# Convolution products of a hybrid decoder given in parts between the GLU groups

### Which function is being tuned?

```python
h = _rmsnorm(x, g_mix)
proj = h @ w_in
q, k, v, g, glu_in, q_xa, gate_logits = jnp.split(proj, SPLITS, axis=-1)
...
a, gt = jnp.split(glu_in, 2, axis=-1)
u = a * jax.nn.sigmoid(gt)
ext = jnp.concatenate([conv_buf.astype(u.dtype), u], axis=1)
y = lax.conv_general_dilated(ext, conv_w[:, None, :].astype(u.dtype), (1,), 'VALID',
                             dimension_numbers=('NWC', 'WIO', 'NWC'),
                             feature_group_count=D_CONV) + conv_b
y = _standardize(y) * ln_g.astype(jnp.float32) + ln_b.astype(jnp.float32)
y = jax.nn.silu(y).astype(glu_in.dtype) @ w_conv_out
```

### Which lines change?

- The convolution of a block is split in `conv_open` (the waits, the banks) and four `conv_part`s of 20 products. While a block ahead still has a GLU to give, its convolution is given in parts, one behind each of the four GLU groups; the waits stand behind the first group. The last convolutions of a tile are given whole.
- `AHEAD = (3, 2)`: tile 0 now gives GLU block 2 ahead of the loop and runs three blocks ahead, tile 1 two as before.
- SyncE stores `uc` before it waits for the buffer `up`; the copy of the samples' convolution state (`scs`) moves from the stage of tile 1 to near the end of that tile.
- GpSimd builds both tap matrices of tile 0 before it issues weight load 3, without the wait for `up`; those of tile 1 wait for the last residual row of tile 0 (`y`).
- On VectorE the samples' group-norm statistics `gns` go from behind the GLU product of block 3 to behind the convolution of block 0; four (not six) of the samples' convolution sums are done in tile 0. The samples' rotations, masks (`s_within`) and a bank are moved.

```diff
-SCONV_EARLY = {114 + 2 * i: i for i in range(6)}
+SCONV_EARLY = {117 + i: i for i in range(4)}
 SCONV_FIRST = len(SCONV_EARLY)
-SCONV_LATE = {0: (6,), 1: (7, 8), 2: (9, 10), 3: (11, 12), 4: (13, 14), 5: (15,)}
+SCONV_LATE = {0: (4, 5), 1: (6, 7), 2: (8, 9), 3: (10, 11), 4: (12, 13), 5: (14, 15)}
+AHEAD = (3, 2)
...
-            def glu_half(cc, hf):
+            def glu_half(cc, hf, between=None):
...
+                    if between is not None:
+                        if hf == 0 and name == "ga":
+                            conv_open(between)
+                        conv_part(between, 2 * hf + (name == "gg"))
...
-            def conv(cc):
-                a, us_ = Ab[cc % 2], up[(8 * u + cc) % 3]
+            def conv_open(cc):
+                us_ = up[(8 * u + cc) % 3]
                 pe.wait_ge(p_tap.s, p_tap.at(*P, "A", cc))
                 pe.wait_ge(upld[(8 * u + cc) % 3].s, upld[(8 * u + cc) % 3].at(u, cc))
...
                 for k in range(2):
                     b, s, v = bank(P + ("cv", cc, k), d_out, *P, "accQ", cc, k)
-                    bs.append(b)
                     if v:
                         pe.wait_ge(s, v)
+
+            def conv_part(cc, gb):
+                a, us_ = Ab[cc % 2], up[(8 * u + cc) % 3]
+                for m in range(MT):
+                    for k, j in ((0, 0), (1, 1), (0, 1), (1, 0)):
+                        rows, outs, g = slice(64 * k, 64 * k + 64), slice(64 * j, 64 * j + 64), 4 * j + gb
+                        ins = pe.matmul(PS[BANK[P + ("cv", cc, k)]][outs, gb * NP:(gb + 1) * NP], a[rows, g, m, :],
+                                        us_[rows, g, m:m + NP], start=m == 0, stop=m == MT - 1)
+                        if gb == 3 and m == MT - 1 and (k, j) == (0, 1):
+                            ins.then_inc(mm.s, mm.hit(*P, "cv", cc, 0))
+                if gb == 3:
+                    ins.then_inc(mm.s, mm.hit(*P, "cv", cc, 1))
+
+            def conv(cc):
+                conv_open(cc)
                 for gb in range(4):
...
+                    conv_part(cc, gb)
...
+                glu(2)
+            ahead = AHEAD[u]
             for cc in range(8):
-                if cc + 2 < 8:
-                    glu(cc + 2)
...
-                conv(cc)
+                if cc + ahead < 8:
+                    for hf in range(2):
+                        glu_half(cc + ahead, hf, cc)
+                else:
+                    conv(cc)
...
             for cc in range(8):
-                if cc + 2 < 8:
-                    gated(cc + 2)
...
+                if cc + AHEAD[u] < 8:
+                    gated(cc + AHEAD[u])
                 for gp in range(2):
                     key = P + ("cv", cc, gp)
...
-        tap_matrices(0, 1)
-        pool.wait_ge(upld[0].s, upld[0].at(0, 0))
-        loads(3)
...
             if not last:
+                loads(WP("dn", 3, 1) + 3)
                 pool.wait_ge(d_out.s, d_out.at("s", "yr", SCONV_FIRST - 1))
+                pool.wait_ge(d_out.s, d_out.at(*P, "y", NC - 1))
                 tap_matrices(1, 0)
-                loads(WP("dn", 3, 1) + 3)
                 tap_matrices(1, 1)
...
                 sp.wait_ge(d_out.s, d_out.at(*P, "ga", cc, 1))
+                sp.dma_start(out=scr_u[cc], in_=uc[cc % 2]).then_inc(ust[n % 2].s, ust[n % 2].hit(u, cc))
+                sp.wait_ge(ust[n % 2].s, ust[n % 2].at(u, cc))
                 if n >= 3:
                     pu, pc = divmod(n - 3, 8)
                     sp.wait_ge(mm.s, mm.at("p", pu, "cv", pc, 1))
                     if pu == 0:
                         sp.wait_ge(a_state.s, a_state.at("p", 0, "halo kept", pc))
-                sp.dma_start(out=scr_u[cc], in_=uc[cc % 2]).then_inc(ust[n % 2].s, ust[n % 2].hit(u, cc))
-                sp.wait_ge(ust[n % 2].s, ust[n % 2].at(u, cc))
                 sp.dma_start(out=up[s][:, :, HL:HL + NP], in_=by_phase(scr_u[cc])).then_inc(upld[s].s, upld[s].hit(u, cc))
...
-                if u and cc == 3:
-                    sp.dma_start(out=scs, in_=sconv[:, 4:30, :]).then_inc(scsst.s, scsst.hit("old"))
...
             if last:
+                sp.dma_start(out=scs, in_=sconv[:, 4:30, :]).then_inc(scsst.s, scsst.hit("old"))
                 sp.wait_ge(d_norm.s, d_norm.at(("s", "f"), "xs"))
```

More of the change, by code:

```diff
@@ L740, in conv @@
                     pe.wait_ge(a_state.s, a_state.at(*P, "halo", cc))
-                bs = []
                 for k in range(2):
                     b, s, v = bank(P + ("cv", cc, k), d_out, *P, "accQ", cc, k)
-                    bs.append(b)
                     if v:
                         pe.wait_ge(s, v)
-                for gb in range(4):
[L748 to L755, removed]
+            def conv_part(cc, gb):
[11 more added lines that the diff above has]
+                conv_open(cc)
+                for gb in range(4):
+                    conv_part(cc, gb)
             def memkv(j):
@@ L943, in tensor_program @@
                 if u == 0:
-                    s_columns(P + ("k", j), ("s", "k", j), (d_out, "s", "k", j, "mul"), actS, ids=None if j else (0,))
+                    s_columns(P + ("k", j), ("s", "k", j), (d_out, "s", "k", j, "mul"), actS, ids=None if j else (3,))
                 if j:
@@ L969, in tensor_program @@
             ring["ids"] = ALL if u else NO_OT
-            if u == 0:
-                s_within()
             def row_scores(k):
@@ L1023, in tensor_program @@
                         last_of[blk] = key
+                        if u == 0 and (j, m, hf) == (0, 0, 0):
+                            s_within()
                         k = 2 * m + hf
@@ L1276, in scalar_program @@
                 gate_half(1, 1)
+                gate(2)
                 for c in range(2):
@@ L1281, in scalar_program @@
             for cc in range(8):
-                if cc + 2 < 8:
-                    gate(cc + 2)
                 if u == 0 and cc == 1:
@@ L1289, in scalar_program @@
                     s_gate_row(("s", "gg", cc // 2), AF.Sigmoid, d_out, "s", "ga", cc // 2)
+                if cc + AHEAD[u] < 8:
+                    gate(cc + AHEAD[u])
                 if u and cc == 0:
@@ L1754, in vector_program @@
                 gated_half(cc, hf)
+            if u == 0:
+                gated(2)
             if u:
@@ L1820, in vector_program @@
                         dve.tensor_tensor(flat(accQ), ps, flat(accQ), ALU.add).then_inc(d_out.s, d_out.hit(*P, "accQ", cc, gp))
+                if u and cc == 0:
+                    ps = PS[BANK["s", "gn"]]
+                    n = NH * NS
+                    dve.wait_ge(mm.s, mm.at("s", "gn"))
+                    dve.tensor_scalar(gns[:, 0, :], ps[:, 0:n], 1.0 / HD, None, ALU.mult).then_inc(d_out.s, d_out.hit("s", "gnmean"))
+                    dve.wait_ge(d_out.s, d_out.at("s", "gnmean"))
+                    dve.tensor_tensor(gns[:, 1, :], gns[:, 0, :], gns[:, 0, :], ALU.mult).then_inc(d_out.s, d_out.hit("s", "gnmsq"))
+                    dve.wait_ge(d_out.s, d_out.at("s", "gnmsq"))
+                    dve.scalar_tensor_tensor(gns[:, 1, :], ps[:, n:2 * n], 1.0 / HD, gns[:, 1, :], ALU.mult,
+                                             ALU.subtract).then_inc(d_out.s, d_out.hit("s", "gnvar"))
                 if u:
@@ L1950, in vector_program @@
                             normed(12 + pr + hf)
-                if u == 0:
+                if u == 0 and j:
                     s_rotated("k", j)
-                    if j:
-                        for c in range(NC):
-                            samples_at(c)
+                    for c in range(NC):
+                        samples_at(c)
                 scored(j, 0)
+                if u == 0 and j == 0:
+                    s_rotated("k", j)
                 if j == 0:
@@ L1963, in vector_program @@
                 if u == 0:
+                    s_scored(j)
                     s_gate(j)
-                    s_scored(j)
                     if j == 0:
@@ L2250, in s_conv_products @@
                 pool.wait_ge(d_out.s, d_out.at("s", "yr", i - 2))
-            if i in (0, 2, 4):
-                g = i // 2
+            if i < 3:
+                g = i
                 pool.wait_ge(extld[g].s, extld[g].at("all"))
@@ L2286, in gpsimd_program @@
         tap_matrices(0, 0)
+        tap_matrices(0, 1)
+        loads(3)
         for c in range(2):
```

### What does the profiler show before the change?

The page is one execution under the profiler, slowest core; times in us unless marked ns, Lnnn a source line. Parts: engine busy times, 40 slices in busy tenths (PEclk is TensorE's granted clock), DMA queues, the critical chain, the costliest instruction groups (busy, mean ns, idle before and its releaser), DMA issues.

```text
span 1525.6 us, 29963 instructions; the slowest of 8 cores (1500.4 to 1525.6 us)
## 1 busy us (share of the span) xinstructions
PE 1420.8 (93%) x9974; PEld 726.7 (48%) x9974; DVE 821.3 (54%) x1459; ACT 625.7 (41%) x1192; POOL 542.7 (36%) x543
## 2 busy tenths in 40 slices
PE   4798999999999989999888788899999999999997
PEld 2354445455644544444443344454555455444443
DVE  3356576575653554444447568774765245434345
ACT  4221667273745454242443123973654124302202
POOL 4444256452254211111116577574615431000002
PEclk9877879999999999999989998999999999999999
DMA  9787794678689999999966685723366365453513
GB/s 198 159 161 119 113 168 92 150 166 172 141 159 212 213 195 182 170 170 150 166 149 182 134 179 106 127 64 62 56 112 125 62 140 82 72 83 56 83 29 118
DMA packets 188844, 201.24 MB, mean 132 GB/s; under 512 B 44286, under 2 KB 169470, under 8 KB 188666
## 3 DMA queue, kind: packets, MB, share of 16 engines
q0 software_dynamic: 96848, 106.21, 47.7%
q1 hardware_dynamic: 91850, 93.12, 20.8%
HBM read 267.89 MB, written 39.31 MB: 201 GB/s over the span
## 4 chain that ended last, share of the span: by engine, by line
PE 80%; DMA 9%; ACT 3%; issue 3%; DVE 3%; POOL 1%; SPq 0%; DVEq 0%; ACTq 0%; POOLq 0%
PE ps L513 69%; DMA wbuf<-w_in 2%; DMA scr_u<-uc 2%; ACT zp L1335 1%; DMA xin<-xp 1%; DMA srs<-S32s 1%; PE ps L751 1%; PE ps L616 1%; PE ps L894 1%; DMA up<-scr_u 1%; PE ps L885 1%; PE ps L982 1%; PE ps L628 1%; POOL prod L2261 1%; PE ps L1007 1%
## 5 line engine op out<-in xcount | busy, mean ns | idle before, releaser
L513 PE MATMUL ps<-actT,wbuf 128*128 128x512 bf16 x2304 | 535.8, 391 | 11.6 <-DMA wbuf<-w_in 3.4
L513 PEld LDWEIGHTS ps<-actT,wbuf 128*128 128x128 bf16 x2304 | 226.2, 100 | 289.4 <-issue 70.2
L513 PE MATMUL ps<-wbuf,actT 128*128 128x512 bf16 x1536 | 358.8, 384 | 4.1 <-DVE S32s L1644 1.3
L513 PE MATMUL ps<-wbuf,rT 128*128 128x512 bf16 x1024 | 232.5, 385 | 0.2
L513 PEld LDWEIGHTS ps<-wbuf,actT 128*128 128x128 bf16 x1536 | 147.5, 99 | 170.0 <-issue 26.4
L2118 DVE SCALAR_TENSOR_TENSOR rT<-ps,ta 128x512 bf16<-128x512 f32 x128 | 88.3, 691 | 144.3 <-ACT ta L1536 144.3
L1536 ACT ACTIVATE ta<-ps 128x512 f32<-128x512 f32 x128 | 76.3, 597 | 206.5 <-PE ps L513 205.6
L513 PEld LDWEIGHTS ps<-wbuf,rT 128*128 128x128 bf16 x1024 | 98.9, 99 | 119.8 <-issue 10.0
L2138 DVE TENSOR_TENSOR merged<-ps,merged 128x512 f32<-128x512 f32 x128 | 88.0, 689 | 107.1 <-PE ps L513 106.5
L1741 DVE TENSOR_TENSOR td<-ps,cs 128x512 f32<-128x512 f32 x128 | 79.5, 683 | 24.0 <-PE ps L513 21.9
L2272 POOL TENSOR_TENSOR Ab<-wtab,chant 128x2560 bf16<-128x2560 bf16 x16 | 72.9, 4555 | 45.8 <-PE ps L751 25.9
(11 more groups left out here) (242 smaller groups left out, 1979.5 us busy)
## 6 DMA issues: line engine op xcount, KB each, us to landing
wbuf<-w_in POOLq DMA_DIRECT2D x38, 1024.0 KB, 12.5
S32s<-sret SPq DMA_DIRECT2D x32, 512.0 KB, 8.3
srs<-S32s SPq DMA_DIRECT2D x32, 512.0 KB, 9.2
wbuf<-w_up POOLq DMA_DIRECT2D x16, 1024.0 KB, 14.3
wbuf<-w_dn POOLq DMA_DIRECT2D x16, 1024.0 KB, 12.0
Kb<-ck POOLq DMA_DIRECT2D x16, 512.0 KB, 13.1
Vb<-cv POOLq DMA_DIRECT2D x16, 512.0 KB, 11.0
yp<-merged SPq DMA_DIRECT2D x16, 512.0 KB, 2.7
```

The lines of the kernel that those rows point to most:

```text
L513: ins = pe.matmul(out, lhsT(kc), rhs(kc), start=kc == 0, stop=kc == 7)
```

### How long did it take before?

| What | us |
|---|---|
| time, median of 3 runs (lowest, highest) | 1527.44 (1526.0, 1540.74) |
| the profiled execution, its own time | 1527.08 |
| its span on the slowest core, core 4 | 1525.6 |
| TensorE busy, share of the span | 1420.8, 93% |
| VectorE busy, share | 821.3, 54% |
| mean granted TensorE clock, core 4 | 0.961 |
| TensorE idle before the first convolution of tile 0 | 9.17 |
| TensorE idle before the first retention scores of tile 0 (line 866) | 3.67 |
| TensorE busy, from 860 to 930 us (tile 1) | 57.14 of 70 |

### What was expected?

TensorE was taken to set the pace in both tiles' GLU and convolution stages. 14.5 + 4 + 5 - 10 - 1.8 - 3 gave about 8 us slower; forecast 1534 us, between 1514 and 1549.

### Faster or slower?

Slower: a run takes 1.6% more time than it did.

The changed kernel took 1564.62 us (median of 4 runs, 1544.71 to 1583.46), the kernel before 1528.97 us beside it: a ratio of 1.0162, 95% interval 1.009 to 1.0234. It is slower by about 2%, some 25 to 34 us. The profiled execution took 1564.92 us. Every ratio here leaves out the executions in which the cores of one die, or of both, show a lower clock than otherwise and the time is longer, as in the one of 1583.46 us.

A forecast was written before the change was run, and what follows sets the result against it.

The forecast's parts named there:

- the wait on the banks of tile 1: Tile 1: TensorE waits 3.6 us for VectorE to free the banks, in each of four steps, 14.5 us.
- what the rest gains: Both tiles: removed waits and some clock give 10 us, tile 0's first convolution 1.8 us, the moved sample products 3 us.
- the statistics done earlier: Tile 1, before a convolution: gns done ahead of their bank's next use removes up to 3.1 us of TensorE idling.
- the state copy moved: Tile 1, before a convolution: the state copy leaves the phased load's queue, which removes a wait of 3.1 us.
- the tap matrices kept off VectorE's residual pass: Tap matrices no longer run beside the 5.47 us residual pass; slack for TensorE put at 2.5 us.
- the moved sample products: In front of the first scores: they may give 3 us of the 3.67 us wait.
- the first convolution's load: Tile 0's first convolution gains at most one group, 1.8 us; tile 1's can lose as much, with fewer groups covering.
- the load's chain is the same: Tile 0, first convolution, which waited 9.17 us: its load's chain is unchanged, so it gains at most 1.8 us.
- Bank waits on accQ in tile 0: Tile 0, eight banks: the second GLU group meets the convolution's old bank, 2 us in two steps, 4 us.
- Clock and later loads: Loss of 5 us in the sum; clock lost behind some of tile 1's four bank waits put at 1 to 2 us.

### Why was the prediction wrong in size and right in direction?

**The main cause.** The changed kernel is 1.6 to 2.2% slower because each convolution, given in parts, opens behind the first GLU group of its step. It then wants PSUM banks and a load that are not ready. With each convolution whole again, and all else of the change kept, the kernel took 1494.68 us, a ratio of 0.9905 to the kernel before on the same chip; the changed kernel, on another, has 1.0222. So the parts cost some 3%, and the rest of the change gains 1%. With the parts moved behind the last two groups, 40 products each, it took 1503.29 us (0.995): two interruptions at a late opening are cheap, opening early is not. In the traces, from these two chips, the GLU and convolution stages of both tiles are 55.1 us longer with parts than with whole convolutions: 24.0 us of waits on banks, 11.5 us more of waits on the first loads, 3.8 us of other idle time, and 15.8 us more of busy time, for the interruptions and the clock.

**Right: the wait on the banks of tile 1.** Forecast were four waits of 3.6 us, from the 1.8 us of one group and the 5.4 us that VectorE needs behind the end of a convolution. The trace has four of 3.64 us, 14.6 us. With two pairs of banks for tile 1's convolutions those waits went and the stage fell from 122.6 to 109.5 us, though a wait of 3.85 us on a load and one of 8.93 us on another bank came in their place.

**Right: what the rest gains.** Some 15 us were forecast for the statistics done earlier, the state copy moved, the tap matrices kept off VectorE's residual pass and the moved sample products. The kernel with whole convolutions is 0.95% faster than the one before, 14 us of 1511 us. That total agrees, in part by luck: it also holds the moved weight load (below), a loss that the forecast did not count, and the terms were not run one by one. The wait of 3.13 us on the statistics and the 3.10 us on the load behind the state copy are gone from its trace, and so are the 2.65 us on `uc` near the tile's start, which the forecast had put at 2.5 us, and the 3.67 us in front of the first retention scores. VectorE's residual pass took 5.47 us beside the tap matrix before; where GpSimd now waits for the last pass, the last four take 1.27 to 1.28 us each. The tap matrix of the kernel before, and the last pass of the changed kernel:

```profile
838.36 4.52 POOL L2272 TENSOR_TENSOR Ab<-wtab,chant 128x2560 bf16<-128x2560 bf16 x1
...
853.59 1.28 DVE L2162 SCALAR_TENSOR_TENSOR merged<-merged,sml,rowg 128x1024 f32<-128x1024 f32 x1 [1.23 <-POOL sml L2231]
```

The Trainium skill (SBUF — State Buffer, section "SBUF: two separate sides") has VectorE, in an instruction with two inputs in SBUF, and GpSimd take turns at a shared pair of ports, the loser held for a whole instruction; the trace agrees, 5.47 us beside a tap matrix of 4.52 us, against 1.28 us alone.

**Wrong: the first convolution's load, forecast as a gain in tile 0 and a small loss in tile 1.** The prediction took "the load's chain is the same" and gave tile 0 1.8 us of gain. It waited 12.34 us, not 9.17 us. The load itself took 5 us longer, as the change also moved a weight load of 1 MB in front of it: with that order undone the wait was 5.92 us and the load took 4.7 us, not 9.5 us. In tile 1 the wait grew from 2.62 to 9.60 us where a growth of at most 1.8 us was allowed: before, 12 GLU groups stood in front of the convolution, and now 9. That is three groups less to cover the load (5.3 us at 1.77 us each), not one; a wait of 2.65 us on `uc`, which had also covered it, was gone, and the convolution still started only 25.6 us into the stage (26.3 us before).

**Wrong: waits that the sum left out.** The samples' products in tile 0 wait 5.74 us for ScalarE, before 1.89 us; they now come 7 us behind the end of a convolution, whose squares ScalarE does first, and not 12 us, as no whole GLU block stands between any more. With whole convolutions it is 3.84 us. The last convolution of tile 0 waits 5.51 us, before and with whole convolutions 2.91 us. Bank waits on accQ in tile 0 are four and sum to 7.8 us (2.34, 2.34, 1.68 and 1.44 us), where two of 2 us were forecast.

**Wrong: the clock, undersized, and the interruptions, left out.** Clock and later loads together had 5 us, and the interruptions nothing. The stage of tile 1 has 11.6 us more busy time than with whole convolutions (91.9 against 80.3 us), of which six steps of four parts make 4.1 us (6 x 0.69, measured between steps without a wait at full clock); 7.5 us are left to the clock, a mean of 0.86 against 0.92. Both tiles together have 11 such steps, 7.6 us, and 8.2 us left to the clock. Behind a wait of 3.64 us a group of 8 products took 3.58 us, at the granted level of 1.2 GHz, and 1.90 us at 2.4 GHz. The prediction priced each wait by its own length and put little on the clock behind it.

In sum: 23.5 us of loss and 14.8 us of gain were forecast, a difference of 8.7 us that was put down as about 8. The runs showed 14 us of gain and, with the parts, about 48 us of loss by the ratios (1.0222 against 0.9905 of 1511 to 1515 us), or 55 us between two slowest cores on two chips. Of these 55 us the bank waits, forecast at 18.5 us, took 24.0 us; the first loads, the clock and the interruptions, forecast at 5 us together, took 11.5, 8.2 and 7.6 us. That is the step that failed most: it priced the early opening by the bank waits and hardly by what comes with it. The forecast of 1534 us and its upper end of 1549 us fell short of the 1564.62 us measured.

### What carries over to other kernels?

Before work is moved earlier, ask for each resource that it needs (bank, load, buffer) when it comes free, and compare that with the new moment: in this kernel VectorE frees a bank about 5.4 us behind the last product, so an opening 1.8 us behind it waits, and one 5.3 us behind it does not. Count how many groups then stand in front of the first use, where no steady state covers it yet, and price a repeated wait with the clock that it costs behind it. A bad reorder can hide a good change: here 1% of gain lay under 3% of loss, and undoing the one piece showed both.

### What did the runs show of the hardware?

Going between products of 128x128 and the small ones of 64x64 has a price: 0.69 us for three more interruptions per step (8.95 against 8.26 us), and 0.24 us for one more (8.50 us with two parts, 862.88 - 854.38 us), about 0.23 us each. All three are steps of the same products, without a wait and at full clock. The Trainium skill (TensorEngine Tiling (Array Packing), section "Key Properties") says that a change of tiling mode drains TensorE; the figures fit that, but no run separates a drain from other costs of the change.

The first chip granted a clock of 0.81, neither 1.2 nor 2.4 GHz, for a long stretch: from about 60 to 230 us in the kernel before, on core 4, and from 160 to 320 us in the changed one on its slowest core, core 3. Core 0 was at 1.00 from 240 to 320 us and ended at 1536.2 us. The Trainium skill (TensorE: Matmul & The Clock Gate, section "Seeing it yourself") tells of such a third state, 13/16 of full speed, when three cores of a die run dense products. The level agrees, 0.81. But the Trainium skill has the whole die at that level, and here cores 0 and 3, of one die, differ; what starts and ends it no run here shows. In the profiled execution of the changed kernel the four cores with a mean clock of 0.951 to 0.955 took 1554.6 to 1563.4 us and the four with 0.971 to 0.974 took 1532.2 to 1541.9 us. So the profiles of the changed kernel and of the whole convolutions on two other chips, which show no such stretch up to 500 us, are the cleaner comparison.
